# Expert items' token rows gathered by an indirect DMA, with the router section reordered

### What is the reference?

```python
def moe_swiglu(h, w_router, w_gu, w_down):
    logits = (h @ w_router).astype(jnp.float32)
    top_val, top_idx = lax.top_k(logits, TOP_K)
    top_w = jax.nn.softmax(top_val, axis=-1)
    gates = jnp.sum(jax.nn.one_hot(top_idx, N_EXPERTS, dtype=jnp.float32) * top_w[..., None], axis=1)
    y = jnp.zeros_like(h)
    for e in range(N_EXPERTS):
        y = y + gates[:, e:e + 1].astype(h.dtype) * swiglu(h, w_gu[e], w_down[e])
    return y
# h is rms_norm(x, g_ffn): (256, 1024); w_gu: (8, 1024, 5632); w_down: (8, 2816, 1024)
```

### Which lines change?

The eight one-hot gather products of an item, and ScalarE's copies of their results, go. ScalarE writes the scaled rows of all tokens (1 MB) once to DRAM. Per item, two small products turn the one-hot matrix into row numbers, VectorE copies them to integers, and the Pool starts an indirect DMA that fetches 128 rows of 4 KB into hTf; the transposes wait for it. In the router section the order is changed: transposes, splits and scaled parts go in half steps, filler products (`keep_warm_r`) are put between TensorE's steps, and the small work for overfull experts and the zeroing of three buffers move from VectorE and ScalarE to the Pool. The pair transposes of tile 0 come half a unit later; `at=1` puts the transposes of the first token half before the second of the four half units of the last product pass, instead of before the fourth. Cut to its core:

```diff
@@ TensorE @@
-            k_rows_last([(U_WO + 2, 4, False), (U_WO + 3, 6, False)], late_left, lambda: transposes(3, 0))
+            k_rows_last([(U_WO + 2, 4, False), (U_WO + 3, 6, False)], late_left, lambda: transposes(3, 0), at=1)
             logits_of(0)
             transposes(3, 1)
+            keep_warm_r(2)
             logits_of(1)
+            keep_warm_r(9)
...
             pe.matmul(ps[:, 6, 0:NE], ones_r[:, :], sel_r[:, 1], start=False, stop=True).then_inc(count_ps, 1)
+            keep_warm_r(5)
...
+            def keep_warm_r(n):
+                for _ in range(n):
+                    pe.matmul(ps[:, 5, :], before_r[:, :], ones_r[:, :].unsqueeze(1).to_broadcast([P, 4, P]),
+                              start=True, stop=True)
...
-            def gather(item):
+            def gather_rows(item):
                 pe.wait_ge(oneh_done, item + 1)
+                for t in range(TT):
+                    last = pe.matmul(ps[:, 2, 0:2], onehot_r[:, t, :], token_r[:, t, :], start=(t == 0),
+                                     stop=(t == TT - 1))
+                last.then_inc(idx_ps, 1)
+            def gather_transposes(item):
+                pe.wait_ge(xg_in, item * 16)
                 for q in range(2):
-                    for n, (part, t) in enumerate(((xs_hi, 0), (xs_hi, 1), (xs_lo, 0), (xs_lo, 1))):
-                        last = pe.matmul(ps[:, 2 + q, :], onehot_r[:, t, :], part[:, t, 512 * q:512 * (q + 1)],
-                                         start=(n == 0), stop=(n == 3))
-                    last.then_inc(xg_ps, 1)
-            def gather_transposes(item):
-                for q in range(2):
-                    pe.wait_ge(xg_done, item * 2 + (q - 1))
...
@@ ScalarE @@
-                    if n - 3 == GATHER_AFTER + 1:
-                        gathered(i + 1)
...
-            split(U_MOE + 1)
...
             x_columns(0)
+            split(U_MOE + 1, halves=(0,))
             x_high(0)
+            split(U_MOE + 1, halves=(1,))
...
+            act.preload_act_table(ACT.Exp)
+            split(U_MOE + 2, halves=(0,))
...
+            def scale_rows(t):
+                act.wait_ge(xs_done, 2 * t + 2)
+                act.activation(xq[:, t], xq[:, t], ACT.Copy, scale=rstd[:, 3, t:t + 1]).then_inc(scaled_done, 1)
...
+            act.wait_ge(scaled_done, TT)
+            act.dma_start(xs_rows.rearrange("(t p) n -> p t n", p=P), xq[:, :, :]).then_inc(rows_out, 16)
...
@@ VectorE @@
+                    if n - 3 == GATHER_AFTER + 1:
+                        dve.wait_ge(idx_ps, i + 1)
+                        dve.tensor_copy(rows_now[:, :], ps[:, 2, 0:1]).then_inc(idx_done, 1)
...
             x_columns(0)
             inverse_of(0)
+            split(U_MOE + 1, halves=(0,))
+            x_low(0, 0)
+            x_low(0, 1)
             add_result(U_MOE - 1, 2, 1)
             x_columns(1)
-            x_low(0)
+            split(U_MOE + 1, halves=(1,))
...
@@ Pool @@
             for t in range(TT):
+                for c in range(2):
+                    cols = slice(512 * c, 512 * c + 512)
+                    pool.wait_ge(x_ready, 9 + 2 * t + c)
+                    pool.tensor_tensor(xq[:, t, cols], x[:, t, cols], g_row[:, cols], ALU.mult).then_inc(gx_done, 1)
...
+            pool.wait_ge(rows_out, 16)
+            items = pool.value_load(table_i[0:1, 0:1], min_val=NE, max_val=MAX_ITEMS)
+            with pool.Fori(0, items) as i:
+                pool.wait_ge(idx_done, i + 1)
+                pool.tensor_tensor(scr8[:, 0, 0:1], ones[:, 0:1], ones[:, 0:1], ALU.mult)
+                pool.drain()
+                pool.indirect_dma_start(hTf[:, :, :].rearrange("p a n -> p (a n)"), None, xs_rows,
+                                        bass.IndirectOffsetOnAxis(ap=rows_now[:, 0:1], axis=0)).then_inc(xg_in, 16)
```

More of the change, by code:

```diff
@@ L26 @@
 I32 = mybir.dt.int32
+U32 = mybir.dt.uint32
 ALU = mybir.AluOpType
@@ L120, in tile_after @@
 def tile_after(n):
-    if n == ITEM_ORDER.index(("pair", 1, 0)):
+    if n == ITEM_ORDER.index(("pair", 1, 1)):
         return 0
@@ L194, in trunk @@
         rw = sb("rw", [P, KT, NE])
+        token_i = sb("token_i", [P, TT, 2], I32)
+        token_r = sb("token_r", [P, TT, 2], F32R)
+        rows_now = sb("rows_now", [P, 1], U32)
+        xs_rows = nc.dram_tensor("xs_rows", (SEQ, D), F32, kind="Internal").ap()
         before_r = sb("before_r", [P, P], F32R)
@@ L270, in trunk @@
         gx_done, xs_hi_done, xs_done = sem("gx_done"), sem("xs_hi_done"), sem("xs_done")
-        rw_done, xT_v, xT_a, count_ps, rest_done = (
-            sem("rw_done"), sem("xT_v"), sem("xT_a"), sem("count_ps"), sem("rest_done"))
+        rw_done, xT_v, xT_a, count_ps, rest_done, gate_done = (
+            sem("rw_done"), sem("xT_v"), sem("xT_a"), sem("count_ps"), sem("rest_done"), sem("gate_done"))
         logits_ps, nmax_done, expo_done, sel_done, pos_ps, tbl_done = (
             sem("logits_ps"), sem("nmax_done"), sem("expo_done"), sem("sel_done"), sem("pos_ps"), sem("tbl_done"))
-        xg_ps, xg_done = sem("xg_ps"), sem("xg_done")
+        scaled_done, rows_out, idx_ps, idx_done, xg_in = (
+            sem("scaled_done"), sem("rows_out"), sem("idx_ps"), sem("idx_done"), sem("xg_in"))
         oneh_done, onehT_ps, onehT_done = sem("oneh_done"), sem("onehT_ps"), sem("onehT_done")
@@ L367, in item @@
                     if first and slot_of(U_MOE + n) == 5 and n < RAW:
-                        sp.wait_ge(gx_done, TT)
+                        sp.wait_ge(gx_done, 2 * TT)
                     load(U_MOE + n,
@@ L405, in _ @@
             pool.iota(iota_i[:, :], pattern=[[1, P]], base=1, channel_multiplier=0)
+            pool.iota(token_i[:, :, :], pattern=[[P, TT], [0, 2]], base=0, channel_multiplier=1)
             pool.drain()
@@ L413, in _ @@
             pool.tensor_copy(iota[:, :], iota_i[:, :])
+            pool.tensor_copy(token_r[:, :, :], token_i[:, :, :])
             pool.drain()
@@ L423, in _ @@
             pool.memset(scr8[:, 0, 0:1], 0.0).then_inc(const_done, 1)
+            pool.wait_ge(z_done, KT)
+            pool.memset(onehotT[:, :, :].bitcast(F32), 0.0).then_inc(onehT_done, 1)
+            pool.wait_ge(s_done, KT)
+            pool.memset(y_hi.bitcast(F32), 0.0)
+            pool.memset(y_lo.bitcast(F32), 0.0).then_inc(yl_done, 1)
             pool.wait_ge(gr_in, 16)
             for t in range(TT):
-                pool.wait_ge(x_ready, 10 + 2 * t)
-                pool.tensor_tensor(xq[:, t], x[:, t], g_row, ALU.mult).then_inc(gx_done, 1)
+                for c in range(2):
+                    cols = slice(512 * c, 512 * c + 512)
+                    pool.wait_ge(x_ready, 9 + 2 * t + c)
+                    pool.tensor_tensor(xq[:, t, cols], x[:, t, cols], g_row[:, cols], ALU.mult).then_inc(gx_done, 1)
@@ new lines, in sum8 @@
+            def sum8(to, rows):
+                pool.tensor_tensor(rows[:, :, 0:4], rows[:, :, 0:4], rows[:, :, 4:8], ALU.add)
+                pool.drain()
+                pool.tensor_tensor(rows[:, :, 0:2], rows[:, :, 0:2], rows[:, :, 2:4], ALU.add)
+                pool.drain()
+                pool.tensor_tensor(to, rows[:, :, 0:1], rows[:, :, 1:2], ALU.add)
+                pool.drain()
+            pool.wait_ge(gate_done, 1)
+            pool.wait_ge(tbl_done, 1)
+            pool.tensor_tensor(pair_gt[:, 0], over.unsqueeze(1).to_broadcast([P, NE, NE]), lower8, ALU.mult)
@@ new lines, in _ @@
+            pool.drain()
+            sum8(overpos.unsqueeze(2), pair_gt[:, 0])
+            for k in range(3):
+                pool.tensor_scalar(scr8[:, k], overpos, float(k), None, ALU.is_equal)
+            pool.drain()
+            pool.tensor_tensor(overhot, scr8, over.unsqueeze(1).to_broadcast([P, 3, NE]), ALU.mult)
+            pool.drain()
+            for what, to, at in ((item_pos[:, :, 0:NE], item_pos, NE), (item_gate[:, :, 1:1 + NE], item_gate, NE + 1)):
+                for t in range(TT):
+                    pool.tensor_tensor(scr8, overhot, what[:, t].unsqueeze(1).to_broadcast([P, 3, NE]), ALU.mult)
+                    pool.drain()
+                    sum8(to[:, t, at:at + 3].unsqueeze(2), scr8)
@@ new lines, in _ @@
+            pool.tensor_scalar(item_pos[:, :, NE:NE + 3], item_pos[:, :, NE:NE + 3], float(-P), None, ALU.add)
+            pool.tensor_tensor(scr8, overhot, iota[:, 0:NE].unsqueeze(1).to_broadcast([P, 3, NE]), ALU.mult)
+            pool.drain()
+            sum8(table[:, 1:4].unsqueeze(2), scr8)
+            pool.tensor_scalar(table[:, 1:4], table[:, 1:4], -1.0, 0.0, ALU.add, ALU.max)
+            pool.drain()
+            pool.tensor_copy(table_i[:, 1:4], table[:, 1:4]).then_inc(rest_done, 1)
@@ L618, in x_high @@
             def x_high(t):
-                act.wait_ge(gx_done, t + 1)
                 act.wait_ge(rstd_done, 3 + t + 1)
-                act.activation(xs_hi[:, t], xq[:, t], ACT.Copy, scale=rstd[:, 3, t:t + 1]).then_inc(xs_hi_done, 1)
+                for c in range(2):
```

(90 more changed lines are left out.)

### Where does the old version spend its time?

The page is one execution under the profiler, slowest core; times in us unless marked ns, Lnnn a source line. Parts: engine busy times, 40 slices in busy tenths (PEclk is TensorE's granted clock), DMA queues, the critical chain, the costliest instruction groups (busy, mean ns, idle before and its releaser), DMA issues.

```text
span 1243.5 us, 18941 instructions
## 1 busy us (share of the span) xinstructions
PE 1208.1 (97%) x6018; PEld 1016.1 (82%) x6018; DVE 999.2 (80%) x1074; ACT 845.1 (68%) x950; POOL 9.2 (1%) x28
## 2 busy tenths in 40 slices
PE   7999999999998889999999999999999999999996
PEld 7997888887997678888888888888888888888885
DVE  5776555556757678899899899899899899899888
ACT  5335444444556557787887787787787788788776
POOL 1000000000000100000000000000000000000000
PEclk9999999999999979999999999999999999999998
DMA  7662655667430689999999999999999999999980
GB/s 232 212 235 89 216 189 182 202 242 230 170 103 1 240 290 334 355 359 357 347 359 355 347 362 340 361 367 347 349 371 347 345 359 362 345 362 357 347 314 34
DMA packets 184194, 351.77 MB, mean 283 GB/s; under 512 B 11812, under 2 KB 71268, under 8 KB 184164
## 3 DMA queue, kind: packets, MB, share of 16 engines
q1 hardware_dynamic: 184048, 351.35, 79.9%
q10 hardware_dynamic: 116, 0.03, 0.0%
HBM read 350.29 MB, written 1.05 MB: 283 GB/s over the span
## 4 chain that ended last, share of the span: by engine, by line
PE 89%; DVE 4%; ACT 2%; issue 2%; DVEq 1%; DMA 0%; ACTq 0%
PE ps L1124 27%; PE ps L1126 27%; PE ps L1125 27%; DVE wlo L702 2%; PE ps L1230 2%; ACT whi L442 1%; PE ps L1482 1%; PE ps L1473 1%; DVEq L1028 1%; PE ps L1490 1%; PE ps L1236 1%; PE ps L1508 1%; PE ps L1509 1%; PE ps L1201 1%; DVE act_sb L747 0%
## 5 line engine op out<-in xcount | busy, mean ns | idle before, releaser
L702 DVE TENSOR_TENSOR wlo<-raw,whi 128x1024 fp32r<-128x1024 f32 x664 | 792.6, 1221 | 166.8 <-ACT whi L442 151.1
L442 ACT ACTIVATE whi<-raw 128x1024 fp32r<-128x1024 f32 x664 | 694.7, 1060 | 279.7 <-PE ps L1126 275.7
L1124 PE MATMUL ps<-whi,hT_hi 128*128 128x512 f32 x912 | 361.7, 397 | 1.0 <-DVE hT_lo L734 0.8
L1126 PE MATMUL ps<-whi,hT_lo 128*128 128x512 f32 x912 | 356.5, 391 | 0.0
L1125 PE MATMUL ps<-wlo,hT_hi 128*128 128x512 f32 x912 | 356.0, 390 | 0.0
L1124 PEld LDWEIGHTS ps<-whi,hT_hi 128*128 128x128 f32 x912 | 172.2, 189 | 36.2 <-issue 0.8
L1126 PEld LDWEIGHTS ps<-whi,hT_lo 128*128 128x128 f32 x912 | 171.7, 188 | 36.7
L1125 PEld LDWEIGHTS ps<-wlo,hT_hi 128*128 128x128 f32 x912 | 172.3, 189 | 34.4
L1124 PE MATMUL ps<-whi,actT_hi 128*128 128x512 f32 x440 | 172.4, 392 | 0.0
L1126 PE MATMUL ps<-whi,actT_lo 128*128 128x512 f32 x440 | 171.6, 390 | 0.0
L1125 PE MATMUL ps<-wlo,actT_hi 128*128 128x512 f32 x440 | 171.2, 389 | 0.0
(11 more groups left out here) (206 smaller groups left out, 857.6 us busy)
## 6 DMA issues: line engine op xcount, KB each, us to landing
raw<-in_moe_w_gu SPq DMA_DIRECT2D x358, 512.0 KB, 5.2
raw<-in_moe_w_down SPq DMA_DIRECT2D x176, 512.0 KB, 5.0
raw<-in_ffn_w_gu SPq DMA_DIRECT2D x44, 512.0 KB, 4.7
raw<-in_a_w_in SPq DMA_DIRECT2D x24, 512.0 KB, 4.5
raw<-in_ffn_w_down SPq DMA_DIRECT2D x22, 512.0 KB, 3.9
raw<-in_w_kv SPq DMA_DIRECT2D x16, 512.0 KB, 9.6
raw<-in_a_w_out SPq DMA_DIRECT2D x8, 512.0 KB, 8.6
raw<-in_b_w_q SPq DMA_DIRECT2D x8, 512.0 KB, 4.1
```

The lines of the kernel that those rows point to most:

```text
L442: act.activation(whi[:, ring(at)], slot(s)[:, h * HALF:(h + 1) * HALF], ACT.Copy).then_inc(hi_done, 1)
L702: dve.tensor_tensor(wlo[:, ring(at)], slot(s)[:, h * HALF:(h + 1) * HALF], whi[:, ring(at)], ALU.subtract).then_inc(lo_done, 1)
L1124: pe.matmul(to, left[0], right[0], start=first, stop=False, skip_group_check=True)
L1126: return pe.matmul(to, left[1], right[0], start=False, stop=last, skip_group_check=True)
```

### How fast was the old version?

| | |
|---|---|
| median of the runs | 1244.78 us |
| profiled execution: time / span | 1245.2 / 1243.5 us |
| granted TensorE clock, mean | 0.99 |
| TensorE busy | 1208.1 us, 97% |
| VectorE busy | 999.2 us, 80% |
| ScalarE busy | 845.1 us, 68% |
| GpSimd (Pool) busy | 9.2 us, 1% |
| DMA | 351.77 MB, mean 283 GB/s |
| landing of a 512 KB weight load of the experts | 5.2 us after its issue |
| chain that ended last | PE 89%, DVE 4%, ACT 2% |

### What was expected?

The prediction took TensorE to bound the kernel, busy 99.76 of 100 us in a steady item. It summed 1244.8 - 12 (gather) + 9 (waits) - 6 (router section) = 1235.8, say 1236 us, range 1221 to 1259.

### Did it help?

Run time went up by 3.5%.

The changed kernel takes 1288.45 us, median of 4 runs (1286.52 to 1290.12), against 1244.94 us of the kernel before (4 runs): ratio 1.035, 95% interval 1.0331 to 1.0369. It is 43.5 us slower.

The account below looks back on a forecast made before the run.

Parts of the forecast that it names:

- the gather's products come off its path, 12 us: Item loop: two products of two columns at 0.3 us replace a 1.81 us gather, eight times, taking 12 us off.
- VectorE copies the row numbers only 5.8 us after the gather: Steady item: VectorE copies the index only after the unit's second split, so with the copy 5.8 us after the gather.
- 2.8 us were forecast: Steady item: time left for the Pool's descriptors and 512 KB through DMA engines 0.99 busy, before the transposes.
- Half of that rate: Item loop: half of the DMA engines' 356 GB/s, giving 2.9 us for the gathered rows' 512 KB.
- the 1 us: Item loop: estimated time ahead of the gathered bytes, added to their 2.9 us.
- the forecast 1.1 us: Item loop: TensorE's wait per item for the gathered rows, 9 us in all.
- the rival: Item loop: rows land like weight loads, 5.2 us, Pool 1 us; 4.4 us lost per item, 1262 us; slower 0.32.
- The router section gains 6 us: Router gap: earlier first token half, one-hots 2 us earlier, and fillers holding full clock; 6 us booked.
- the 5 to 8 us: Router gap: range of the gain from reordering and full clock, the gather's 7 us falling to under 4.
- the booked 6 us: Router gap: the part booked of 5 to 8 us, as ScalarE has scaling and a store, VectorE fewer small steps.

### Why was the prediction wrong?

The measured outcome is 43.5 us slower; 9 us faster was forecast. The main cause is TensorE's wait for the indirect DMA: 52.0 us over eight items by the trace, and 16.4 us more because the clock halved in each wait (that much came back when filler products kept TensorE busy in the waits). Reading the rows one tile later, one constant, took both away, 70.5 us, and made the kernel 1217.91 us. From kernel to kernel the steps are: the reordered router section -15.6 us (measured with the product gather put back: 1229.81 us against 1245.45 us of the kernel before beside it), the gather's products off TensorE -11.9 us (1217.91 against 1229.81), the waits and their clock +70.5 us (1288.45 against 1217.91). That these three add up to the whole is no evidence, as each starts where the one before it ends. The evidence for the last is that 52.0 us of waits in the trace and the 16.4 us that the fillers gave back make 68.4 of its 70.5 us.

- **TensorE bounds the loop, and the gather's products come off its path, 12 us.** Right: 11.9 us.
- **VectorE copies the row numbers only 5.8 us after the gather, because that copy stands behind a unit's splits.** Right: in the steady item 5.65 us from the end of the row-number products (580.81) to the end of the copy (586.46). This left the Pool and the DMA 3.1 us before TensorE was ready for the transposes at 589.54, where 2.8 us were forecast.
- **"Half of that rate gives 2.9 us for the bytes, and I estimate 1 us ahead of them: a wait of 1.1 us per item, 9 us in all."** This step failed. From the copy to the landing it took 9.3 us, not 3.9: 2.0 us until the indirect DMA's instruction starts, 1.1 us in it, 6.1 us more to the landing (in the steady item at 586 to 596 us). The estimate priced bytes by a rate and left 1 us for all the rest. With the weight loads held back around the gather the landing was still 4.5 us from the start of the instruction; in one such item the bytes took only 2.0 us of it, 1.8 us passed ahead of them and 0.6 us behind. Beside the loads the landing was 7.5 us, and with rows of 1 KB still 6.1 us. Together with the 2.0 us ahead of the instruction, this is what the 1 us stood for. The wait was 6.5 us per item: the forecast 1.1 us and the chain's missing 5.4. The price that the profile before did hold, 5.2 us from issue to landing of a weight load, was used only for the rival.
- **The rival, slower: a landing like a weight load's, a wait of 3.4 us and 1 us of clock, 1262 us.** The mechanism was the right one, and slower had a chance of 0.32, but the stated range, 1221 to 1259 us, ended short of this rival's own 1262. Its size was short again: the Pool took 3.1 us with the indirect DMA's instruction, not 1 us, the landing from the end of that instruction 6.1 us, not 5.2, and the clock cost 2.05 us per item, not 1 (with 24 filler products in the wait the kernel took 1272.08 us in place of 1288.45).
- **The router section gains 6 us.** The direction was right and the size too small: 15.6 us, measured with the product gather put back. The first expert product came 5.3 us earlier in the changed kernel (437.82 against 443.12 us), in line with the 5 to 8 us that were forecast up to there; the booked 6 us left out what follows. Beyond that, the first products ran at full clock; the wait of 3.2 us of the first item's first pair transposes for VectorE, which the profile before has (row below), and the slow clock after it were gone (VectorE no longer does the small work for overfull experts, and these transposes come half a unit later; the two were not separated); and the items became 0.4 us shorter each (97.37 against 97.79 us; why was not tested). Without the filler products of the router section, 5.8 us of the 15.6 were lost again.

```profile
462.92 0.98 PE L1230 MATMUL ps<-ident,act_sb 128*128 128x128 f32 x4 [3.19 <-DVE act_sb L747]
```

The Trainium skill, DMA: Bandwidth & Descriptors, section "Anatomy of one DMA", fits a DMA issued from GpSimd as 2.0 us plus bytes over 436e3; for 512 KB that is an estimate of 3.2 us. The run that held the weight loads back agrees with it only behind the Pool's instruction: 3.4 us from its end, but 4.5 us from its start, and the instruction alone took 1.1 us. Beside the weight loads the measurement decides: 7.5 us from the start of the instruction and 6.4 us from its end, 3.2 us above the fit. The same page, section "Queues, rings and completion order", says that each engine takes turns between the queues that have work, packet by packet; the landings are in line with that, as rows of 1 KB beside the loads landed 1.6 us later after the start of the instruction than rows of 4 KB without them (6.1 against 4.5 us), but no run here shows the turns themselves.

### What carries over to other kernels?

When work is moved from a bound engine to a DMA, time its whole chain before the consumer is placed: who computes the index and behind what in its queue, the issuing engine's steps, the DMA's own instruction, the landing under the load that the engines carry, and not bytes by a rate. Here 15.2 us from the row-number product to the rows stood against a window of 9 us; where the window is short, move the reader to a later place before anything else, which cost nothing here (1217.91 us). An earlier copy of the row numbers on VectorE, which had them 5.5 us before it copied them, was not tried. Price a wait of the bound engine with the clock that it loses after it, 2 us for each wait of 6 us in this kernel.

### What did the runs show of the hardware?

- The landing of the same 512 KB gather depends on the traffic beside it: 7.5 us from the start of its instruction (7.0 to 8.0) beside weight loads (in the item at 588 to 596 us the DMA engines moved 380 GB/s), 4.5 us (4.2 to 4.8) with the loads held back. In one item of the latter 1.8 us passed before its bytes moved, and they moved in 2.0 us.
- Rows of 1 KB instead of 4 KB, a quarter of the bytes and a third of the packets, shortened the landing beside the loads by only 1.4 us, to 6.1 us.
- A one-column operation of the Pool took 1.09 us, and 0.85 us passed between it and the start of the indirect DMA's instruction (6.7 us over eight items).
- Sixteen filler products in the router section, in gaps of TensorE of 2.4 us and less, held the granted clock at 1.00 from 434 to 437 us, where it was 0.50 without them; that was worth 5.8 us.
- TensorE's waits of 6.5 us (mean) for the rows left it at a granted clock of 0.50 behind them (596 to 599 us in one item), which cost 2.05 us per wait; 24 filler products in each wait took that cost away.
